# The position transform of a Fourier mixer on inputs folded about the middle of the sequence

## What was changed

The constant matrix for the positions has 512 rows in place of 1024: the cosine rows 0 to 255, the cosine row 256, and the negated sine rows 1 to 255. VectorE makes a folded copy `uf` of the input: position 0, the sums u(s) + u(512 - s) for s from 1 to 255, a zero, and the differences u(s) - u(512 - s). The middle position 256 goes into the first column of `umid`, whose other columns are zero. TensorE multiplies the first two tiles of `uf` by the cosine half of `cw`, the last two by the sine half, and adds `umid` times the cosine half to the third tile. The position transform then takes 4 matmuls per group in place of 8, and waits for each tile of `fa` by itself. The fold stands in VectorE's stream between `add_mod(1)` and `add_mod(2)`.

```diff
@@ -114,8 +114,10 @@
         w_in = k3(WB[:, 8192:24576], COLS)
         toep = k3(WB[:, 4096:4096 + HEADS * TW], TW)
         chan = WB[:, 7680:7936]
-        fa = WB[:, 17408:21504].rearrange("p (s g c d) -> p s g c d", s=NT, g=GROUPS, c=2)
-        dft = WB[:, 8192:12288].rearrange("p (c s n) -> p c s n", c=2, s=NT)
+        fa = WB[:, 17408:19456].rearrange("p (s g d) -> p s g d", s=NT, g=GROUPS)
+        uf = k3(WB[:, 19456:21504], S)
+        umid = k3(WB[:, 10240:10752], P)
+        dft = k3(WB[:, 8192:10240], S)
         gate_row = WB[:, 8192:9216]
         scale_row = WB[:, 9216:10240]
         shift_row = WB[:, 10240:11264]
@@ -244,6 +246,7 @@
         prob_tr = sem("prob_tr")
         pv_mm = sem("pv_mm")
         oss_mm = sem("oss_mm")
+        fold_ok = sem("fold_ok")
         fa_mm = sem("fa_mm")
         fy_mm = sem("fy_mm")
         row_mm = sem("row_mm")
@@ -373,7 +376,7 @@
             sp.dma_start(wf.rearrange("p (g d) -> p g d", g=GROUPS), A["w_fourier"].rearrange("l g c d -> c (l g) d"))\
                 .then_inc(in_wf, 16)
             sp.dma_start(chan, A["const_chan"]).then_inc(in_wf, 16)
-            sp.dma_start(dft, A["const_dft"].rearrange("c (s p) n -> p c s n", p=P)).then_inc(in_dft, 16)
+            sp.dma_start(dft, A["const_dft"].rearrange("(s p) n -> p s n", p=P)).then_inc(in_dft, 16)
             sp.wait_ge(skew_out, 16)
 
             row = HEADS * (REL + 1)
@@ -526,24 +529,23 @@
             last.then_inc(cw_mm, 1)
 
             pe.wait_ge(cw_ok, 1)
-            for i in range(8):
-                st, gp = i // 2, i % 2
-                if i >= 4:
-                    pe.wait_ge(fa_v if i % 2 else fa_a, (i - 4) // 2 + 1)
-                for g in range(2 * gp, 2 * gp + 2):
-                    last = pe.matmul(bank[i % 4][:, (g % 2) * 256:(g % 2) * 256 + 256],
-                                     uT[:, g, st * P:(st + 1) * P], cw[:, g, :, :], start=True, stop=True)
+            pe.wait_ge(fold_ok, 1)
+            for c in range(NT):
+                for g in range(GROUPS):
+                    last = pe.matmul(bank[c][:, g * P:(g + 1) * P], uf[:, g, c * P:(c + 1) * P], cw[:, g, c // 2, :],
+                                     start=True, stop=(c != 2))
+                    if c == 2:
+                        last = pe.matmul(bank[c][:, g * P:(g + 1) * P], umid[:, g, :], cw[:, g, 0, :],
+                                         start=False, stop=True)
                 last.then_inc(fa_mm, 1)
-            pe.wait_ge(fa_a, 4)
-            pe.wait_ge(fa_v, 4)
             pe.wait_ge(in_dft, 16)
             for g in range(GROUPS):
                 if g >= 2:
                     pe.wait_ge(fy_ok, g - 1)
-                for c in range(2):
-                    for s in range(NT):
-                        last = pe.matmul(bank[4 + g % 2][:, :], fa[:, s, g, c, :], dft[:, c, s, :],
-                                         start=(c == 0 and s == 0), stop=(c == 1 and s == NT - 1))
+                for c in range(NT):
+                    pe.wait_ge(fa_v if c % 2 else fa_a, c // 2 + 1)
+                    last = pe.matmul(bank[4 + g % 2][:, :], fa[:, c, g, :], dft[:, c, :],
+                                     start=(c == 0), stop=(c == NT - 1))
                 last.then_inc(fy_mm, 1)
 
 
@@ -833,10 +835,9 @@
             for c in range(2):
                 last = act.activation(cw[:, :, c, :], bank[c][:, :].rearrange("p (g d) -> p g d", g=GROUPS), ACT.Copy)
             last.then_inc(cw_ok, 1)
-            for i in range(0, 8, 2):
+            for i in range(0, NT, 2):
                 act.wait_ge(fa_mm, i + 1)
-                act.activation(fa[:, i // 2, 0:2, :, :].rearrange("p g c d -> p (g c d)"), bank[i % 4][:, :], ACT.Copy)\
-                    .then_inc(fa_a, 1)
+                act.activation(fa[:, i, :, :].rearrange("p g d -> p (g d)"), bank[i][:, :], ACT.Copy).then_inc(fa_a, 1)
             for g in range(GROUPS):
                 act.wait_ge(fy_mm, g + 1)
                 act.activation(mixT[:, g, :], bank[4 + g % 2][:, :], ACT.Copy).then_inc(fy_ok, 1)
@@ -1004,11 +1005,20 @@
                 if g >= 2:
                     qk_norm(g - 2)
             add_mod(1)
+            half = S // 2
+            dve.wait_ge(vu_ok, 8)
+            dve.wait_ge(proj_mm, 16)
+            dve.memset(uf[:, :, half:half + 1], 0.0)
+            dve.memset(umid[:, :, 1:P], 0.0)
+            dve.tensor_copy(umid[:, :, 0:1], uT[:, :, half:half + 1])
+            dve.tensor_copy(uf[:, :, 0:1], uT[:, :, 0:1])
+            dve.tensor_tensor(uf[:, :, 1:half], uT[:, :, 1:half], uT[:, :, S - 1:half:-1], ALU.add)
+            dve.tensor_tensor(uf[:, :, half + 1:S], uT[:, :, 1:half], uT[:, :, S - 1:half:-1], ALU.subtract)\
+                .then_inc(fold_ok, 1)
             add_mod(2)
-            for i in range(1, 8, 2):
+            for i in range(1, NT, 2):
                 dve.wait_ge(fa_mm, i + 1)
-                dve.tensor_copy(fa[:, i // 2, 2:4, :, :].rearrange("p g c d -> p (g c d)"), bank[i % 4][:, :])\
-                    .then_inc(fa_v, 1)
+                dve.tensor_copy(fa[:, i, :, :].rearrange("p g d -> p (g d)"), bank[i][:, :]).then_inc(fa_v, 1)
 
             def output_norm(h):
                 dve.wait_ge(o_root, h + 1)
@@ -1358,7 +1368,9 @@
     s = np.arange(S)
     ang = 2 * np.pi * (np.outer(s, s) % S) / S
     norm = 1 / math.sqrt(S * DV)
-    dft = np.stack([np.cos(ang) * norm, -np.sin(ang) * norm]).astype(f)
+    half = S // 2
+    dft = np.concatenate([np.cos(ang[0:half]), np.cos(ang[half:half + 1]), -np.sin(ang[1:half])]).astype(f)
+    dft = (dft * norm).astype(f)
 
     rel = np.arange(REL) - (S - 1)
     nb = NBUCKET // 2
```

## The computation

```python
def fourier_mix(u, w_f):
    B, S, _ = u.shape
    ug = u.reshape(B, S, N_FOURIER_GROUPS, FOURIER_GROUP).astype(jnp.float32)
    f = jnp.fft.fftn(ug, axes=(1, 3), norm="ortho").real
    y = jnp.einsum("bsgc,gcd->bsgd", f.astype(u.dtype), w_f)
    return y.reshape(B, S, FOURIER_WIDTH)
...
    h = modulate(rmsnorm(x, g_mix[l]), sh_a, sc_a)
    proj = h @ w_in[l]
    u_f = proj[..., :f0]
...
    y_f = fourier_mix(u_f, w_fourier[l])
    y_d = diff_attention(q, k, v, rel_bias, lam, lam_init, g_subln[l])
    mix = jnp.concatenate([y_f, y_d], axis=-1) @ w_out[l]
    x = x + gt_a[:, None, :] * mix
    h = modulate(rmsnorm(x, g_ffn[l]), sh_f, sc_f)
    y = moe(h, w_router[l], b_router[l], w1[l], b1[l], w2[l], b2[l])
    x = x + gt_f[:, None, :] * y
```

## Baseline

| what | value |
|---|---|
| time, median of 3 runs | 1562.24 us (1560.99 to 1565.74) |
| the profiled execution's own time | 1562.28 us |
| its span | 1560.4 us |
| TensorE matmul busy | 1438.0 us (92%) |
| VectorE busy | 387.4 us (25%) |
| ScalarE busy | 273.5 us (18%) |
| GpSimd busy | 345.8 us (22%) |
| mean traffic of the transfers | 306 GB/s |
| chain that ended last | TensorE 62%, transfers 32% |

### Profiler output for the unedited kernel

How to read it: one execution, slowest core, us unless ns; L and a number is a source line. 1 busy time by engine, 2 the same in 40 slices (tenths; PEclk the granted TensorE clock), 3 DMA queues, 4 the chain that set the end, 5 groups by cost and what they waited for, 6 DMA issues and landing times.

```text
span 1560.4 us, 28470 instructions
## 1 busy us (share of the span) xinstructions
PE 1438.0 (92%) x10863; PEld 658.0 (42%) x10864; DVE 387.4 (25%) x897; ACT 273.5 (18%) x564; POOL 345.8 (22%) x594
## 2 busy tenths in 40 slices
PE   5999989898799999889999999999998879999895
PEld 1444435446344443334444444444443324444342
DVE  2110015335422222222222222222221112222221
ACT  2261125611011111111111111111111001111111
POOL 0000030060222222222222222222222212222222
PEclk9999999998799999999999999999999889999998
DMA  9905640145449999996993799999999999399982
GB/s 383 386 1 215 243 177 4 42 164 194 193 165 405 357 408 410 409 409 259 410 405 119 270 404 411 410 385 408 408 408 411 408 408 391 133 410 404 412 336 64
DMA packets 94818, 477.74 MB, mean 306 GB/s; under 512 B 9942, under 2 KB 10670, under 8 KB 58698
## 3 DMA queue, kind: packets, MB, share of 16 engines
q1 hardware_dynamic: 82704, 457.00, 71.9%
q0 software_dynamic: 11616, 20.21, 5.9%
q10 hardware_dynamic: 474, 0.19, 0.1%
HBM read 465.02 MB, written 20.20 MB: 311 GB/s over the span
## 4 chain that ended last, share of the span: by engine, by line
PE 62%; DMA 32%; ACT 2%; POOL 1%; DVE 1%; issue 1%; SPq 1%; POOLq 0%; DVEq 0%; ACTq 0%
PE bank L706 25%; DMA WA<-w 15%; DMA WB<-w 14%; PE bank L731 12%; PE bank L512 7%; PE bank L624 3%; DMA WB<-w_in 2%; PE bank L545 2%; PE bank L692 1%; PE bank L715 1%; PE bank L723 1%; PE bank L596 1%; PE bank L472 1%; POOL WB L1209 1%; PE bank L585 1%
## 5 line engine op out<-in xcount | busy, mean ns | idle before, releaser
L706 PE MATMUL bank<-WA,WORK 128*32 128x512 f32 x3008 | 358.0, 605 | 26.8 <-DMA WA<-w 26.8
L706 PE MATMUL bank<-WB,WORK 128*32 128x512 f32 x2752 | 328.4, 606 | 21.1 <-DMA WB<-w 21.0
L706 PEld LDWEIGHTS bank<-WA,WORK 128*32 128x32 f32 x3008 | 139.8, 111 | 180.7 <-issue 49.9
L706 PEld LDWEIGHTS bank<-WB,WORK 128*32 128x32 f32 x2752 | 130.6, 111 | 159.7 <-issue 38.0
L1255 POOL DMA_INDIRECT acc_dram<-WORK,scur x90 | 131.3, 1459 | 221.7 <-DVE WORK L1174 208.0
L731 PE MATMUL bank<-WA,WORK 128*32 128x512 f32 x1504 | 180.2, 597 | 0.0
L1159 DVE TENSOR_SCALAR WORK<-bank 128x256 f32<-128x256 f32 x90 | 38.2, 425 | 552.7 <-PE bank L706 552.7
L731 PE MATMUL bank<-WB,WORK 128*32 128x512 f32 x1376 | 164.1, 595 | 0.0
L1171 DVE TENSOR_TENSOR WORK<-WORK,bank 64x512 f32<-64x512 f32 x90 | 61.2, 680 | 282.5 <-ACT WORK L894 282.5
L888 ACT ACTIVATE WORK<-bank 128x256 f32<-128x256 f32 x90 | 34.6, 384 | 489.5 <-PE bank L715 489.5
L512 PE MATMUL bank<-WB 128*128 128x512 f32 x256 | 112.9, 599 | 2.6 <-DMA WB<-w_in 2.6
(11 more groups left out here) (209 smaller groups left out, 1007.6 us busy)
## 6 DMA issues: line engine op xcount, KB each, us to landing
WA<-w SPq DMA_DIRECT2D x64, 2048.0 KB, 15.2
WB<-w SPq DMA_DIRECT2D x64, 2048.0 KB, 15.6
WA<-w SPq DMA_DIRECT2D x64, 1024.0 KB, 8.0
WB<-w SPq DMA_DIRECT2D x64, 1024.0 KB, 8.0
WA<-w_ada SPq DMA_DIRECT2D x12, 2048.0 KB, 19.5
WB<-w_in SPq DMA_DIRECT2D x1, 4096.0 KB, 36.2
WB<-w_in SPq DMA_DIRECT2D x2, 2048.0 KB, 32.1
WB<-w_out SPq DMA_DIRECT2D x1, 3584.0 KB, 11.5
```

Source lines behind the costliest of these rows:

```text
L706: last = pe.matmul(bank[0][32 * n:32 * n + 32, :], xgT[:, k % 2, (k // 2) * 32:(k // 2) * 32 + 32], w1[:, k, 512 * n:512 * n + 512], start ...
```

## Forecast, written ahead of the run

TensorE was taken to set the time where the change acts. Savings of 13.9 + 2.2 + 0.8 = 16.9 us, with the fold costing nothing, gave 1545.5 us, range 1541.5 to 1549.5 us.

## Timing with the edit

The edit saved 0.89% of the run time.

The changed kernel took 1549.24 us (median of 6 runs, 1540.97 to 1552.64) beside 1561.2 us for the kernel before (6 runs): a ratio of 0.9911, 95% interval 0.9892 to 0.9931. By the ratio that is 13.9 us less, by the interval 10.8 to 16.9 us; the two medians themselves lie 12.0 us apart. Savings in this document are taken from the ratios. The forecast was 1545.5 us within 1541.5 to 1549.5 us, and its sum was a saving of 16.9 us.

A forecast was written before the change was run, and what follows sets the result against it.

The forecast's parts named there:

- position transform: On TensorE in the Fourier stage: the folded form keeps 32 of 64 records of 0.433 us, so 13.86 us go.
- channel transform: On TensorE in the Fourier stage: 40 records of 128 columns take about 4.95 us in place of 7.17, a further 2.2 us.
- pause of 0.83 us: On TensorE ahead of the position transform: first blocks are consumed while the last is copied, so it should mostly go.
- The three terms: Position transform, channel transform and pause in the Fourier stage: 13.9 + 2.2 + 0.8 = 16.9 us saved.
- matmuls almost without a break: Chain of waits from last projection to first attention scores: runs through TensorE's matmuls, with no transfer on it.
- fold on VectorE: After the last projection, during the modulation product: about 3.5 us added, ending near 173 us, costing nothing.
- reversed reads: In VectorE's fold, strongest way to a slower kernel: tenfold cost, over 17 us held back, clock falls, about 1568 us; slower 0.02.
- The shift was to be rigid: Everything behind the Fourier stage, expert loop and its transfers included, moves forward with TensorE's progress, so the gain is kept.

## Review

### Why the prediction was right

The forecast was 16.9 us less, 1545.5 us. Measured by the ratios were 13.9 us less in one comparison (medians 1549.24 us beside 1561.2) and 17.1 us less in another (1548.42 beside 1566.02). The main cause is TensorE's work on the critical path: the position transform went from 64 records of the trace (two for each float32 matmul) to 32, and from 27.72 to 13.75 us. With the position transform made twice in the changed kernel, so that the 64 records are back and everything else stays folded, the time rose from 1548.42 to 1559.19 us. The stretch from the last projection to the end of the position transform rose from 29.84 to 43.57 us; in the kernel before it took 47.08 us.

- The position transform was to give 13.86 us, half of 64 records of 0.433 us. It gave 13.97 us. The channel transform and the position transform follow one another on TensorE in the chain of waits, so what they lose is lost from the path.
- The channel transform was to take 4.95 us for 40 records of 128 columns in place of 7.17. It took 4.74 us, though it has more instructions.
- The pause of 0.83 us ahead of the position transform was to go, since it now waits tile by tile. It went entirely. The three terms give 17.23 us where 16.9 were forecast.
- The prediction read the chain as matmuls almost without a break, from the last projection to the first attention scores. That reading was too simple. Between the modulation product and the channel transform lie 4.32 us, which hold a copy of 0.70 us on VectorE and copies of 1.09 us on ScalarE, and behind the position transform stand three pieces of 4.7 us on GpSimd for the modulation rows. All of these have the same length in both kernels, so the saving did not suffer.
- The fold on VectorE was to take 3.5 us and to hide behind the modulation product. It took 2.94 us, with 3.43 us of idle time behind it. With the fold alone added to the kernel before, the time was 1565.06 us beside 1566.02 (ratio 0.9989, 0.9976 to 1.0002). The reversed reads, named as the way to a slower kernel, cost nothing: 1,020 elements with one operand read backwards took 1.22 us, where 1,024 read forwards took 1.24 us. The Trainium skill, page "VectorE: DVE Perf Modes", section "Mode 1× (REGULAR) — the baseline", says that the plain mode makes no assumptions and works with float32 and unusual strides; the trace agrees, as the reversed float32 operand took no extra time.
- The shift was to be rigid, so that all that the Fourier stage saves is saved at the end. For the start of the expert loop and its transfers this held within the scatter. With the position transform made four times in the changed kernel, the stretch up to its end took 71.04 us, 41.2 us more than in the changed kernel; the profile was still 40.3 us behind at the last weight request (39.7 us at the first one in the loop). For the whole time it is not shown: of the 41.2 us the timed runs have 37.1 by the ratios, and of the 17.2 us saved the two comparisons have 13.9, with an interval that ends at 16.9, and 17.1. The forecast put everything behind the stage at no change, and gave the granted clock no term. Everything behind the Fourier stage took from 1341.2 to 1351.6 us in eight profiles, 4.2 us apart in two profiles of the same kernel (the changed one with the transform made twice). Spells at a lower granted clock are part of that scatter. In both profiles of the changed kernel the slot gates, the 32 records at the end of the router, took 5.7 us in place of 4.2, and the last product of the experts 5.18 us in place of 3.48, the latter at a granted clock of 0.67 in place of 1.00. Such spells are as large as the 3 us between the forecast and the first comparison; that they are its cause is not shown. The Trainium skill, page "TensorE: Matmul & The Clock Gate", Part 1, says of the start of a kernel that the number of matmuls at the low clock differs from run to run. The trace has the like for the slot gates, far behind the start: 5.61 and 4.28 us for the same 32 records in two profiles of one kernel, though on two chips.
- The range ended at 1549.5 us, and the median of 1549.24 us fell just inside it, while the single runs went from 1540.97 to 1552.64 us. The terms of the stage were right by their mechanism; that the whole time lay inside the range was in part luck.

What stays open: the slow last product was there in both profiles of the changed kernel and with the fold alone, and absent in both of the kernel before and in all three with the transform repeated. The same three profiles were slow in the work right behind the last weight transfer (8.8 to 8.9 us in place of 7.5 at most). The runs do not tell whether that is chance or belongs to the kernels. They do not tell either why the added 41.2 us cost 37.1 us.

### What to carry to other kernels

A symmetry of a constant matrix halves a matmul chain for the price of one add and one subtract on the inputs, and the stage keeps all of it where TensorE is the path and the folding engine is idle; here the stage became 17.2 us shorter (the whole kernel 13.9 and 17.1 us in two comparisons) for 2.9 us of VectorE work in a gap. The place to fold is ahead of the step that VectorE waits for anyway. When a shift of a per cent is to be read from the whole time, take the stage's own length from the trace (here the same to 0.01 us in each pair of profiles of one kernel) and expect the rest to scatter by several microseconds.

### What the runs showed of the hardware that was not expected

- An idle time of TensorE of the same length can be followed by work at either clock level: behind 2.13 us of idle time the last product of the experts ran at 2.4 GHz throughout in the kernel before (3.48 us, granted clock 1.00) and for part of it at 1.2 GHz in the changed one (5.18 us, granted clock 0.67).
- A tensor operation of VectorE with one operand read backwards ran as fast as one read forwards (1.22 us for 1,020 float32 elements).
- Halving the columns of a float32 matmul from 256 to 128 about halved its record, though each needs its own weight load: 7.17 us for 32 records of 256 columns is 0.224 us each, 0.89 us for 8 records of 128 columns is 0.111 us each. The first 18 records of 128 columns took 2.27 us, 0.126 us each, at the same granted clock of 1.00.
